# Keeping x and h of two token blocks in SBUF instead of passing them through DRAM, in a two-layer trunk step with expert retrieval

## The chip, the core and the metric

The kernel is one program on one core of a Trainium2 chip. Its engines are TensorE (PE, with its weight loads PEld), VectorE (DVE), ScalarE (ACT), GpSimd (POOL) and SyncE (SP); 16 DMA engines move data between DRAM and SBUF. The metric is the device time of one execution in microseconds (us).

## The reference, cut to what matters

There are 128 context tokens and 512 sample tokens of width 1024, and two layers. Each layer mixes the tokens of a group (layer 0: convolution and attention; layer 1: Fourier mixing and a gated convolution), adds the result to the residual x, and then retrieves experts for every token:

```
for l in (0, 1):
    hc, hs = modulate(xc, ...), modulate(xs, ...)          # norm "hT" of the kernel
    oc, o_s = mixer(hc), mixer(hs)
    xc, xs = xc + gate * oc, xs + gate * o_s
    hc, hs = modulate(xc, ...), modulate(xs, ...)          # norm "h2T": the h of this text
    xc, xs = xc + gate5 * peer(hc), xs + gate5 * peer(hs)
y = rms_norm(x, final_g)
```

In `peer` a token picks, for each of 8 heads, 16 of 16384 experts by scores `h @ wq` against keys. It takes the dot product of h with the 16 rows of table U (4 KB each, float32), and adds up the 16 rows of table V with those weights. So a block of 128 tokens reads 128 x 128 rows from U and as many from V.

## The kernel before, in words

The tokens are five blocks of 128 (context, then samples 0 to 3), in two layers: ten segments, 0 to 9, handled one after another. Segment 0 and 5 are the context block, 1 and 6 sample block 0. For each of its 128 steps a segment gathers 128 rows of U into `u_ring` and 128 rows of V into `v_ring` (`gather_u` L850, `gather_v` L860, on POOL's queue, 512 KB each). DVE makes a dot product with `h_cur` (L1762), and PE adds up the V rows into `ps_v` four steps at a time (L946). The rings hold 8 gathers each; POOL waits for the dot product or the sum that frees the place, so POOL, DVE and PE run in lockstep with the gathers.

The mixers and scores of later blocks are put between these steps: PE, ACT and DVE each have one written-out order of instructions, in which `rows(n)` stands for n retrieval steps, with counts from the table `RATES`. An engine that waits inside a mixer therefore also holds back the steps behind it. SP has its own written-out order, which loads weights into three slots `w_slots` (a load waits until PE has read the slot's last content) and does the transfers of this text. `plan_weights` gives the first 35 weight slices nine slots instead, of which slot 7 is the space of `h_next` and `x_seg`, and slot 8 that of `g_seg` and `t_seg`.

A mixer works part by part (`PARTS`). The parts of one block, (0, context), (0, sample, 0), (0, sample, 1), (1, context) and (1, sample, 0), end so: `mix_out` on DVE adds the output to `XM` (L2114); `norm` for "h2T" squares on ACT and scales on DVE (L1939 to L1942) into `h2_tile`; `turn_h` on PE transposes it; `scores` takes eight slices of wq with their keys (L426, L428), transposes the keys (PE L1231, copied out by ACT L1625), projects (PE L1029), and sends the scores to DRAM (`sc`). For the one-block sample parts `scores` uses `XM[:, 0]` as its scratch (`q_sb`, `ky_sb`, `stage`).

`XM` has four blocks, for the samples. The context block and sample block 0 both use `XM[:, 0]`, so their x goes to DRAM (`xa`, L714 in `out_end`) after the mixer, comes back into `x_seg` when the segment is near its end (L753), goes to DRAM again with the segment's result (`xb`, L760, layer 0 only), and comes back into `XM` for layer 1 (L664). Their h goes to DRAM (`hs`, L723 in `prep`) and comes back into `h_next` (L750), from which `take_h` copies it into `h_cur`. SP does all this in line: `out_end` holds the loads of wq until x is mixed, and `prep` holds the third slice of wq until h has reached DRAM. On the side of the engines, ACT's `scores` waits for the two stores where `XM[:, 0]` becomes scratch (the sample parts with q = 0), and DVE's `norm` of layer 1 waits for the store to `xa`, since it writes h over x. The core of it:

```
sp.wait_ge(S("x_mixed", l, g), 1)
sp.dma_start(xa[seg_of(l, g, 0)], XM[:, 0, :]).then_inc(S("xa_out", l, g), 16)
```

Of the kernel before, what the change touches and what calls it, by code (L numbers as in the profile page):

```python
# [12 lines left out]
P = 128  # L13
# [9 lines left out]
NW = 3  # L23
# [50 lines left out]
LOADED = (0, 1, 5, 6)  # L74
STORED = (0, 1, 5, 6, 7, 8, 9)
# [91 lines left out]
def plan_weights():  # L167
# [41 lines left out]
    for entry in order:  # L209
# [4 lines left out]
        slot = n % NWA if n < early else (n - early) % NW  # L214
# [7 lines left out]
def build(nc, T, outs):  # L222
# [4 lines left out]
    with ExitStack() as ctx:  # L227
# [11 lines left out]
        xa = dram("xa", [10, P, D])  # L239
        xb = dram("xb", [5, P, D])  # L240
        hs = dram("hs", [10, P, D])
# [71 lines left out]
        h_landed = sem("h_landed")  # L313
# [177 lines left out]
        def h2_tile(l, g, b):  # L491

            if g == SMP and b > 0:
                return CAT[:, b * D:(b + 1) * D]
            return CAT[:, D:2 * D] if l == 0 else XM[:, b, :]

        def x_home(seg):

            return x_seg if seg in LOADED else XM[:, (seg - 1) % 5, :]
# [34 lines left out]
        def q_sb(l, g, q, j):  # L534
            if beside_attention(l, g, q):
                return XM[:, 0, j * P:(j + 1) * P]
# [3 lines left out]
        def ky_sb(l, g, q):  # L540
            home = XM[:, 0, 256:512] if beside_attention(l, g, q) else AR[:, 768:1024]
            return home.rearrange("p (j k) -> p j k", j=2)

        def stage(l, g, q, j):
            if beside_attention(l, g, q):
                home = XM[:, 0, 512 + 256 * j:768 + 256 * j]
# [50 lines left out]
        def _(sp):  # L597
# [50 lines left out]
            def mix_in(l, g):  # L648
# [3 lines left out]
                x_in(l, g)  # L652
# [5 lines left out]
            def x_in(l, g, lo=0, hi=4):  # L658
                for b in range(lo, min(hi, 1 if (l, g) == (1, SMP) else len(BLOCKS[g]))):
                    if l == 1:  # L660
                        src = xb[BLOCKS[g][b]]
                    else:
                        src = T["x_prompt" if g == CTX else "x_sample"][0, b * P:(b + 1) * P, :]
                    sp.dma_start(XM[:, b, :], src).then_inc(S("xm_in", l, g), 16)  # L664
                if (l, g) == (1, CTX):
                    sp.dma_start(sw_raw, T["short_conv_w"][0]).then_inc(S("cw_in", l, g), 16)
# [40 lines left out]
            def out_in(l, g):  # L707
                gate_in(l, g)
                wout_in(l, g, 0)
                out_end(l, g)  # L710

            def out_end(l, g):
                sp.wait_ge(S("x_mixed", l, g), 1)
                sp.dma_start(xa[seg_of(l, g, 0)], XM[:, 0, :]).then_inc(S("xa_out", l, g), 16)  # L714

            def prep(l, g, q):

                for s in range(8):
                    load_weight(sp, ("wq", l, g, q, s), T["peer_wq"][l], s * WC,
                                extra=T["peer_keys"][l].rearrange("h j k d -> k (h j) d")[:, 2 * s:2 * s + 2, :])  # L720
                    if s == 1 and q == 0:
                        sp.wait_ge(S("h2_tok", l, g), 1)
                        sp.dma_start(hs[seg_of(l, g, 0)], h2_tile(l, g, 0)).then_inc(S("hs_out", l, g), 16)  # L723
# [1539 lines left out]
```

## Time and profile before

| | us |
|---|---|
| runs of the kernel before | 4144.16, 4133.09, 4139.40; median 4139.4 |
| the profiled execution | 4147.25 |
| its span in the trace | 4145.5 |

The profile is that of one execution; it took 4147.25 us, of which the span, from the first to the last instruction, is 4145.5 us. PE is busy for 2172.6 us of the span, DVE for 2682.9, ACT for 1090.7 and POOL, which only issues gathers, for 2445.6. The DMA engines moved 1565.25 MB. Time in a table below is in us from the start of the span; a DMA share is the mean busy share of the 16 DMA engines, and can read a little over 1. The granted clock of PE is a share of its full speed.

### The profile page before, as it was taken

What the parts mean: (1) busy time and instruction counts of PE and PEld (TensorE: products, weight loads), DVE (VectorE), ACT (ScalarE), POOL (GpSimd) and SP (SyncE); (2) the same over time, 40 slices, a digit from 0 to 9 for tenths busy, and PEclk for the clock granted to TensorE, in tenths of its full rate; (3) what the DMA queues carried; (4) which work ended last, traced back from release to release, by engine and by line L of the source; (5) the groups of instructions that cost most, each with busy time, mean ns of one, the idle gap of its engine ahead of it and who ended that gap; (6) DMA issues with size and microseconds to landing.
All of it is one profiled execution on the core that took longest, in us unless ns stands there. A gap on an engine that the chain in (4) does not pass through costs nothing.

```text
span 4145.5 us, 37058 instructions
## 1 busy us (share of the span) xinstructions
PE 2172.6 (52%) x10669; PEld 1009.0 (24%) x10669; DVE 2682.9 (65%) x6891; ACT 1090.7 (26%) x3658; POOL 2445.6 (59%) x2564
## 2 busy tenths in 40 slices
PE   5677666656667533334653588537933333333333
PEld 3444333342244200002430133414500000000000
DVE  3547847857776667676557655567476767776763
ACT  1222223323323222222232212222322222222221
POOL 0135445655556577775557555465577777777775
PEclk7788677776577756566875798768955556655567
DMA  9778999999999999999999999999999999999998
GB/s 331 257 284 317 340 330 363 404 393 406 361 347 382 404 408 409 409 408 381 373 397 408 379 362 365 375 407 364 344 408 410 409 409 407 409 404 405 405 407 319
DMA packets 524509, 1565.25 MB, mean 378 GB/s; under 512 B 48639, under 2 KB 172271, under 8 KB 524180
## 3 DMA queue, kind: packets, MB, share of 16 engines
q0 software_dynamic: 368640, 1342.34, 82.6%
q1 hardware_dynamic: 140846, 208.02, 14.1%
q10 hardware_dynamic: 14822, 12.53, 0.9%
q8 instruction: 87, 1.43, 0.1%
q14 instruction: 114, 0.93, 0.1%
HBM read 1548.58 MB, written 14.12 MB: 377 GB/s over the span
## 4 chain that ended last, share of the span: by engine, by line
DMA 32%; PE 19%; POOL 11%; DVE 10%; issue 7%; SPq 3%; ACT 2%; POOLq 0%; ACTq 0%; DVEq 0%
DMA v_ring<-in_peer_v_dram,idx_v 24%; PE ps_v L946 8%; POOL v_ring L860 8%; PE ps_box L1029 6%; DVE u_ring L1762 4%; DMA u_ring<-in_peer_u_dram,idx 4%; POOL u_ring L850 3%; DMA w_slots<-in_peer_keys_dram 2%; SPq L428 2%; PE ps_box L1217 1%; DVE HT L2023 1%; DMA w_slots<-in_w_out_odd_dram 1%; PE ps_box L1184 1%; PE ps_box L1165 1%; SPq L426 1%
## 5 line engine op out<-in xcount | busy, mean ns | idle before, releaser
L1762 DVE CUSTOM_DVE_ANT_0 u_ring<-u_ring,h_cur 128x1024 f32<-128x1024 f32 x1280 | 1531.8, 1217 | 656.9 <-DMA u_ring<-in_peer_u_dram,idx 648.7
L946 PE MATMUL ps_v<-v_ring,w_diag 128*32 128x512 f32 x5088 | 1004.2, 931 | 1475.1 <-DMA v_ring<-in_peer_v_dram,idx_v 1348.2
L850 POOL DMA_INDIRECT u_ring<-in_peer_u_dram,idx x1280 | 1218.6, 952 | 887.9 <-DVE act_v L1762 397.0
L860 POOL DMA_INDIRECT v_ring<-in_peer_v_dram,idx_v x1264 | 1211.8, 959 | 787.2 <-PE ps_v L946 446.3
L946 PEld LDWEIGHTS ps_v<-v_ring,w_diag 128*32 128x32 f32 x5088 | 194.5, 147 | 2181.8 <-issue 2065.7
L1346 ACT ACTIVATE w_v<-w_tok 32x4 f32<-32x4 f32 x1280 | 265.5, 207 | 695.3 <-DVE w_tok L1825 675.1
L1029 PE MATMUL ps_box<-HT,w_slots 128*128 128x128 f32 (+3 forms) x1696 | 428.5, 415 | 20.6 <-DMA w_slots<-in_w_in_odd_dram 13.2
L1029 PEld LDWEIGHTS ps_box<-HT,w_slots 128*128 128x128 f32 x1696 | 282.7, 211 | 175.3 <-issue 126.8
L1356 ACT ACTIVATE idx_v<-idx 32x4 uint32<-32x4 uint32 x1280 | 265.5, 207 | 217.0 <-PE ps_v L946 201.6
L1362 ACT ACT_TABLE_LOAD x79 | 101.4, 1283 | 361.0 <-DVE act_v L1762 353.2
L1771 DVE TENSOR_TENSOR w_diag<-w_v,eye 128x128 f32<-128x128 f32 x320 | 92.2, 288 | 144.4 <-ACT w_v L1346 128.7
L2023 DVE SCALAR_TENSOR_TENSOR HT<-AR,HT 128x128 f32<-128x128 f32 (+1 forms) x480 | 145.6, 379 | 0.1
L1029 PE MATMUL ps_box<-CAT,w_slots 128*128 128x128 f32 x768 | 116.8, 323 | 9.2 <-ACT XM L1625 8.4
L1029 PEld LDWEIGHTS ps_box<-CAT,w_slots 128*128 128x128 f32 x768 | 114.2, 239 | 14.2 <-ACT XM L1625 8.7
L1762 DVE DVE_READ_ACCUMULATOR2_ANT act_v<- 128x1 f32 x1280 | 105.4, 82 | 0.0
L1231 PE MATMUL ps_box<-ident,w_slots 128*128 128x128 f32 x112 | 29.3, 353 | 142.7 <-DMA w_slots<-in_peer_keys_dram 110.2
L1368 ACT ACT_TABLE_LOAD x79 | 101.4, 1283 | 1.8 <-ACT AR L1643 0.4
L1108 PE MATMUL ps_box<-AR,HT 128*128 128x64 f32 x336 | 61.1, 342 | 45.2 <-ACT HT L1555 43.7
L1825 DVE SCALAR_TENSOR_TENSOR w_tok<-gelu_v,ex_rec,ex 128x16 f32<-128x16 f32 x80 | 18.9, 236 | 101.5 <-issue 98.9
L1108 PEld LDWEIGHTS ps_box<-AR,HT 128*128 128x128 f32 x336 | 55.3, 250 | 91.8 <-issue 83.5
L1217 PE MATMUL ps_box<-w_slots,CAT 128*128 128x256 f32 x320 | 74.3, 392 | 2.9 <-ACT CAT L1585 2.9
L1629 ACT ACTIVATE AR<-ps_box 128x128 f32<-128x128 f32 (+2 forms) x64 | 22.8, 356 | 193.4 <-PE ps_box L1029 193.3
(216 smaller groups left out, 2275.1 us busy)
## 6 DMA issues: line engine op xcount, KB each, us to landing
w_slots<-in_peer_wq_dram SPq DMA_DIRECT2D x56, 1024.0 KB, 17.9
w_slots<-in_w_mod_dram SPq DMA_DIRECT2D x34, 1024.0 KB, 9.6
u_ring<-in_peer_u_dram,idx POOLq DMA_INDIRECT x1280, 12.5
v_ring<-in_peer_v_dram,idx_v POOLq DMA_INDIRECT x1272, 12.4
w_slots<-in_w_in_odd_dram SPq DMA_DIRECT2D x16, 1024.0 KB, 16.6
w_slots<-in_w_out_even_dram SPq DMA_DIRECT2D x12, 1024.0 KB, 11.3
w_slots<-in_w_out_odd_dram SPq DMA_DIRECT2D x12, 1024.0 KB, 31.4
v_ring<-in_w_mod_dram SPq DMA_DIRECT2D x11, 1024.0 KB, 13.4
```

Of the source, the lines that this page charges most:

```text
L850: pool.indirect_dma_start(out=u_ring[:, k % NU, :], out_offset=None, in_=u_rows, in_offset=bass.IndirectOffsetOnAxis(ap=idx[:, h % 2, k:k ...
L860: pool.indirect_dma_start(out=v_ring[:, k % NV, :], out_offset=None, in_=v_rows, in_offset=bass.IndirectOffsetOnAxis(ap=idx_v[:, h % 2, k: ...
L946: last = nc.tensor.matmul(ps_v[QUARTER * q:QUARTER * q + QUARTER, 512 * half:512 * half + 512], w_diag[:, c % GROUPS, q, :], ring[:, (r - ...
L1029: last = nc.tensor.matmul(out, w[:, c, col:col + P], h[:, c, :], start=(c == 0), stop=(c == DC - 1))
L1108: last = nc.tensor.matmul(box[:, 0:HD], prob_t[:, kb, :], v_t[:, kb, HD * (h // 4):HD * (h // 4) + HD], start=(kb == 0), stop=(kb == nk // ...
L1217: last = nc.tensor.matmul(box[:, 0:WC], cat(b)[:, c, :], w[:, c, :], start=(c == 0), stop=(c == 7))
L1346: last = nc.scalar.activation(dst, src, ACT.Copy)
L1356: last = nc.scalar.activation(dst, src, ACT.Copy)
L1362: nc.scalar.activation(gelu_v[:, h % 2, :], act_v[:, h % 2, :], ACT.Gelu_apprx_tanh).then_inc(gelu_done, 1)
L1368: nc.scalar.activation(ex[:, h % 4, :], fv[:, h % 2, :], ACT.Exp, bias=neg_max[:, h % 2:h % 2 + 1], accum_out=ex_sum[:, h % 4:h % 4 + 1]). ...
L1762: nc.vector.tensor_tensor_reduce(u_ring[:, k % NU, :], u_ring[:, k % NU, :], h_cur[:, :], 1.0, 0.0, ALU.mult, ALU.add, act_v[:, h % 2, k:k ...
L2023: ins = nc.vector.scalar_tensor_tensor(out[:, c, :], src, cw[:, c, j:j + 1], out[:, c, :], ALU.mult, ALU.add)
```

## The change

The x of the context block now stays in `x_seg` from its first mixer to its end, and that of sample block 0 in `XM[:, 0]`, like the x of the other sample blocks. The context mixer of layer 0 reads x from `XM[:, 0]`, where it is loaded, and writes the sum to `x_seg`; sample block 0 is loaded into `XM[:, 0]` afterwards, as before. The h of both blocks is written straight into `h_next`. With that `xa`, `hs` and `xb` are gone with all transfers to and from them, and so are SP's waits for those transfers, ACT's wait in `scores`, DVE's in `norm`, and the wait for the reload in front of the norms of layer 1. The scratch of the one-block sample scores moves from `XM[:, 0]` to `small(0)` and `small(1)`, 1024 columns of `AR`. The gate row of the segment (`g_seg`) is still loaded, by `load_gate`; in the context part of layer 0 this load moves from the second to the fifth slice of wq. The last of the early weight slices, the last of `w_out` for the context block, goes to slot 8 instead of 7, since DVE now writes `x_seg` while PE reads that slice.

```diff
-LOADED = (0, 1, 5, 6)
-STORED = (0, 1, 5, 6, 7, 8, 9)
+GATED = (0, 1, 5, 6)
+STORED = (5, 6, 7, 8, 9)
...
-        slot = n % NWA if n < early else (n - early) % NW
+        slot = NWA - 1 if n == early - 1 else n % NWA if n < early else (n - early) % NW
...
-        xa = dram("xa", [10, P, D])
-        xb = dram("xb", [5, P, D])
-        hs = dram("hs", [10, P, D])
...
         def h2_tile(l, g, b):
 
-            if g == SMP and b > 0:
-                return CAT[:, b * D:(b + 1) * D]
-            return CAT[:, D:2 * D] if l == 0 else XM[:, b, :]
+            return CAT[:, b * D:(b + 1) * D] if b else h_next
 
         def x_home(seg):
 
-            return x_seg if seg in LOADED else XM[:, (seg - 1) % 5, :]
+            return XM[:, seg % 5 - 1, :] if seg % 5 else x_seg
+
+        def x_rows(l, g, b, mixed):
+
+            return x_seg if g == CTX and (l or mixed) else XM[:, b, :]
...
-                return XM[:, 0, j * P:(j + 1) * P]
+                return small(0)[:, j * P:(j + 1) * P]
-            home = XM[:, 0, 256:512] if beside_attention(l, g, q) else AR[:, 768:1024]
+            home = small(0)[:, 256:512] if beside_attention(l, g, q) else AR[:, 768:1024]
-                home = XM[:, 0, 512 + 256 * j:768 + 256 * j]
+                home = small(1)[:, 256 * j:256 * j + 256]
...
-                x_in(l, g)
+                if g == CTX:
+                    sp.dma_start(sw_raw, T["short_conv_w"][0]).then_inc(S("cw_in", l, g), 16)
...
-            def x_in(l, g, lo=0, hi=4):
-                for b in range(lo, min(hi, 1 if (l, g) == (1, SMP) else len(BLOCKS[g]))):
-                    if l == 1:
-                        src = xb[BLOCKS[g][b]]
-                    else:
-                        src = T["x_prompt" if g == CTX else "x_sample"][0, b * P:(b + 1) * P, :]
-                    sp.dma_start(XM[:, b, :], src).then_inc(S("xm_in", l, g), 16)
-                if (l, g) == (1, CTX):
-                    sp.dma_start(sw_raw, T["short_conv_w"][0]).then_inc(S("cw_in", l, g), 16)
+            def x_in(g, lo=0, hi=4):
+                for b in range(lo, min(hi, len(BLOCKS[g]))):
+                    src = T["x_prompt" if g == CTX else "x_sample"][0, b * P:(b + 1) * P, :]
+                    sp.dma_start(XM[:, b, :], src).then_inc(S("xm_in", g), 16)
...
-                out_end(l, g)
-
-            def out_end(l, g):
-                sp.wait_ge(S("x_mixed", l, g), 1)
-                sp.dma_start(xa[seg_of(l, g, 0)], XM[:, 0, :]).then_inc(S("xa_out", l, g), 16)
...
-                    if s == 1 and q == 0:
+                    if s == 4 and (l, g) == (0, CTX):
                         sp.wait_ge(S("h2_tok", l, g), 1)
-                        sp.dma_start(hs[seg_of(l, g, 0)], h2_tile(l, g, 0)).then_inc(S("hs_out", l, g), 16)
-                        sp.wait_ge(S("hs_out", l, g), 16)
-                        sp.wait_ge(S("xa_out", l, g), 16)
-                        if (l, g) == (0, CTX):
-                            load_h(0)
-                            load_seg(0, 0, CTX)
-                        elif g == SMP:
-                            load_h(5 * l + 1)
-                    if s == 4 and (l, g) == (0, CTX):
                         bc_in(0, SMP)
-                        x_in(0, SMP, 0, 1)
+                        x_in(SMP, 0, 1)
+                        load_gate(0, CTX)
...
-            def load_h(seg):
-                n = LOADED.index(seg)
-                if n:
-                    sp.wait_ge(h_ready, LOADED[n - 1] + 1)
-                sp.dma_start(h_next[:, :], hs[seg]).then_inc(h_landed, 16)
-
-            def load_seg(seg, l, g):
-                sp.dma_start(x_seg[:, :], xa[seg]).then_inc(seg_landed, 16)
+            def load_gate(l, g):
                 sp.dma_start(g_seg[:, :], modrow[l, g, 5].partition_broadcast(P)).then_inc(seg_landed, 16)
 
-            def store_seg(seg, l):
-
-                if l == 0:
-                    wait(sp, x_new, seg + 1)
-                    sp.dma_start(xb[seg], x_seg[:, :]).then_inc(x_stored, 16)
-                else:
-                    wait(sp, y_new, seg - 4)
-                    dst = y_prompt[0] if seg == 5 else y_sample[0].rearrange("(b p) d -> b p d", p=P)[seg - 6]
-                    sp.dma_start(dst, t_seg[:, :]).then_inc(x_stored, 16)
+            def store_seg(seg):
+
+                wait(sp, y_new, seg - 4)
+                dst = y_prompt[0] if seg == 5 else y_sample[0].rearrange("(b p) d -> b p d", p=P)[seg - 6]
+                sp.dma_start(dst, t_seg[:, :]).then_inc(x_stored, 16)
...
-            out_end(0, CTX)
...
-            store_seg(0, 0)
-            load_seg(1, 0, SMP)
+            sp.wait_ge(x_new, 1)
+            load_gate(0, SMP)
...
-            store_seg(1, 0)
+            sp.wait_ge(x_new, 2)
...
-            load_h(5)
+            sp.wait_ge(S("h2_tok", 1, CTX), 1)
...
-                if seg in LOADED:
-                    act.wait_ge(h_landed, 16 * LOADED.index(seg) + 16)
-                    src = h_next
-                else:
-                    l, b = seg // 5, (seg - 1) % 5
-                    act.wait_ge(S("h2_tok", l, SMP), b + 1)
-                    src = h2_tile(l, SMP, b)
+                l, g, b = seg // 5, int(seg % 5 > 0), max(seg % 5 - 1, 0)
+                act.wait_ge(S("h2_tok", l, g), b + 1)
+                src = h2_tile(l, g, b)
...
-                if (l, g, q) == (1, SMP, None):
-                    act.wait_ge(S("xm_in", l, g), 16)
-                    act.wait_ge(x_new, hi + 1)
+                if q is None and l == 1:
+                    act.wait_ge(x_new, hi + g)
                 elif q is None:
-                    act.wait_ge(S("xm_in", l, g), 16 * hi)
+                    act.wait_ge(S("xm_in", g), 16 * hi)
...
-                if first == 0 and (g, q) == (SMP, 0):
-                    act.wait_ge(S("hs_out", l, g), 16)
-                    act.wait_ge(S("xa_out", l, g), 16)
...
-                    if l == 1 and q == 0:
-                        dve.wait_ge(S("xa_out", l, g), 16)
...
-                        last = nc.vector.tensor_tensor(XM[:, lo, at], XM[:, lo, at], small(half)[:, :], ALU.add)
+                        last = nc.vector.tensor_tensor(x_rows(l, g, lo, True)[:, at], x_rows(l, g, lo, False)[:, at], small(half)[:, :],
+                                                       ALU.add)
```

## Rows read from the trace of the kernel before

**Rows 1.** The page's head and its busy shares in 40 slices.

```profile
span 4145.5 us, 37058 instructions
...
DMA  9778999999999999999999999999999999999998
```

**Rows 2.** The page's DMA queues: packets, MB, share of 16 engines' span.

```profile
q0 software_dynamic: 368640, 1342.34, 82.6%
```

**Rows 3.** Windows: busy time per engine, PEclk, DMA share, GB/s.

```profile
550.00:580.00 30.00, 12.86 (x72) 9.25 (x71) 25.18 (x67) 5.44 (x11) 9.06 (x9) 0.66 0.88 308
890.00:920.00 30.00, 20.69 (x148) 16.09 (x147) 15.46 (x43) 11.99 (x45) 14.67 (x16) 0.84 1.03 387
2020.00:2050.00 30.00, 13.02 (x92) 9.50 (x81) 16.62 (x30) 8.75 (x16) 10.45 (x12) 0.72 0.93 343
2580.00:2610.00 30.00, 14.22 (x75) 9.84 (x74) 26.13 (x68) 4.58 (x8) 7.80 (x8) 0.66 0.89 314
3310.00:3730.00 420.00, 144.90 (x648) 27.22 (x640) 296.80 (x768) 102.28 (x377) 304.60 (x323) 0.59 1.03 407
```

**Rows 4.** DMA issues of the whole program: count, KB each, median us to landing.

```profile
xa<-XM SPq DMA_DIRECT2D x4, 512.0 KB, 4.2
seg_bufs<-hs SPq DMA_DIRECT2D x4, 512.0 KB, 3.6
seg_bufs<-xa SPq DMA_DIRECT2D x4, 512.0 KB, 6.8
...
hs<-CAT SPq DMA_DIRECT2D x2, 512.0 KB, 7.0
xb<-seg_bufs SPq DMA_DIRECT2D x2, 512.0 KB, 13.1
XM<-xb SPq DMA_DIRECT2D x2, 512.0 KB, 17.3
hs<-XM SPq DMA_DIRECT2D x2, 512.0 KB, 14.0
```

**Rows 5.** Who waited for the stores to hs, then to xa: us, times.

```profile
  ACT XM L1625: 25.5, 2
...
  DVE st L1939: 7.4, 2
```

**Rows 6.** Waits, 550 to 630 us: us in total, times, longest.

```profile
POOL v_ring L860 <- PE ps_v L946: 36.8, 3, 18.5
...
PE ps_box L1231 <- issue: 9.6, 1, 9.6
```

**Rows 7.** SP's timeline, 520 to 560 us: start, us, what is issued.

```profile
532.37 1.28 SPq L612 DMA_DIRECT2D modrow<-seg_bufs  x4
551.93 0.35 SPq L714 DMA_DIRECT2D xa<-XM  x1
552.33 0.43 SPq L426 DMA_DIRECT2D w_slots<-in_peer_wq_dram  x1
```

**Rows 8.** SP's timeline in the head, 120 to 260 us.

```profile
128.89 0.82 SPq L646 DMA_DIRECT2D BC<-modrow  x2
151.66 0.32 SPq L714 DMA_DIRECT2D xa<-XM  x1
...
164.68 0.43 SPq L426 DMA_DIRECT2D w_slots<-in_peer_wq_dram  x1
```

**Rows 9.** Windows of the head, columns as in rows 3.

```profile
130.00:150.00 20.00, 17.56 (x52) 9.39 (x52) 5.65 (x12) 5.81 (x9) 0.00 (x0) 0.88 0.14 51
150.00:165.00 15.00, 6.74 (x31) 6.17 (x31) 4.06 (x5) 4.41 (x7) 0.00 (x0) 0.67 0.75 238
165.00:230.00 65.00, 38.80 (x278) 36.03 (x278) 36.18 (x104) 16.07 (x57) 21.70 (x23) 0.81 1.05 379
230.00:420.00 190.00, 144.04 (x538) 82.60 (x536) 123.29 (x293) 56.70 (x160) 87.12 (x91) 0.82 0.79 294
```

**Rows 10.** Waits in the head, 150 to 240 us.

```profile
PE ps_box L1231 <- DMA w_slots<-in_peer_keys_dram: 21.2, 3, 11.7
```

**Rows 11.** PE on weights in seg_bufs: ns min/median/max, first and last start.

```profile
L977 PE MATMUL ps_v<-seg_bufs,cond_t x48: 587/632/635, 38.1 to 109.7; 128*2 128x256 f32 x48
...
L1184 PE MATMUL ps_box<-seg_bufs,CAT x8: 592/592/593, 146.6 to 149.6; 128*128 128x512 f32 x8
```

More of the change, by code:

```diff
@@ L312, in build @@
         diag_done = sem("diag_done")
-        h_landed = sem("h_landed")
         h_ready = sem("h_ready")
@@ L773, in _ @@
                 if (kind, s) == ("wmod", 2):
-                    x_in(0, CTX)
+                    x_in(CTX)
                 elif (kind, s) == ("wmod", 7):
@@ L783, in _ @@
             wout_in(0, CTX, 0)
-            x_in(0, SMP, 1, 4)
+            x_in(SMP, 1, 4)
             sp.wait_ge(S("mod_taken"), 6)
@@ L802, in _ @@
             later_out(0)
-            out_end(0, SMP)
             prep(0, SMP, 0)
@@ L827, in _ @@
             prep(1, CTX, 0)
-            load_h(5)
+            sp.wait_ge(S("h2_tok", 1, CTX), 1)
             mix_in(1, SMP)
             prep_end(1, CTX, 0)
-            odd_in(SMP, lambda: (sp.wait_ge(x_new, 5), load_seg(5, 1, CTX)))
+            odd_in(SMP, lambda: (sp.wait_ge(x_new, 5), load_gate(1, CTX)))
             out_in(1, SMP)
@@ L834, in _ @@
             final_in()
-            wout_in(1, SMP, 1, lambda: (store_seg(5, 1), load_seg(6, 1, SMP)))
+            wout_in(1, SMP, 1, lambda: (store_seg(5), load_gate(1, SMP)))
             prep(1, SMP, 1)
             for seg in range(6, 10):
-                store_seg(seg, 1)
+                store_seg(seg)
         @block.gpsimd
@@ L1455, in cw_sb @@
                 dst = cw if l == 0 else cw_odd
-                act.wait_ge(S("xm_in", l, g), 16 * len(BLOCKS[g]))
+                if l == 0:
+                    act.wait_ge(S("xm_in", g), 16)
                 give(nc.scalar.activation(dst, box[:, 0:4 * rows].rearrange("p (c r) -> p c r", c=4), ACT.Copy), ("cwT", l, g))
@@ L1475, in norm @@
                     junk = h_tile(b) if q is None else CAT[:, b * D:(b + 1) * D]
-                    chain(nc.scalar.activation(junk, XM[:, b, :], ACT.Square, accum_out=st[:, at + b:at + b + 1]))
+                    chain(nc.scalar.activation(junk, x_rows(l, g, b, q is not None), ACT.Square, accum_out=st[:, at + b:at + b + 1]))
                     nc.scalar.activation(st[:, at + 4 + b:at + 5 + b], st[:, at + b:at + b + 1], ACT.Sqrt, bias=eps[:, 0:1],
@@ L1831, in seg_end @@
                 x = x_home(seg)
-                if seg in LOADED:
-                    dve.wait_ge(seg_landed, 32 * LOADED.index(seg) + 32)
+                if seg in GATED:
+                    dve.wait_ge(seg_landed, 16 * GATED.index(seg) + 16)
                 if seg < 2:
@@ L1940, in norm @@
                     dst = h_tile(b) if name == "hT" else h2_tile(l, g, b)
-                    chain(nc.vector.scalar_tensor_tensor(dst, XM[:, b, :], r, BC[:, 0, :], ALU.mult, ALU.mult))
+                    chain(nc.vector.scalar_tensor_tensor(dst, x_rows(l, g, b, q is not None), r, BC[:, 0, :], ALU.mult, ALU.mult))
                     nc.vector.tensor_tensor(dst, dst, BC[:, 1, :], ALU.add).then_inc(S("h_tok" if name == "hT" else "h2_tok", l, g), 1)
```

## The prediction

> **What bounds the kernel now.** I read the page's head and its 40 slices first. From the fifth slice to the last but one, every digit of the DMA row is a 9 [rows 1]. The table of queues says who fills it: POOL's gathers take 82.6% of the 16 engines over the whole span, and move 1342.34 of the 1565.25 MB [rows 2]. The windows give the rate when only gathers run: 407 GB/s at a share of 1.03 [rows 3]. I take 1.03 as the reading of a full queue. So over most of the program the gathers advance as fast as the DMA engines serve them. The next gather waits for a place in a ring, the place for DVE or PE, and these for a gather that lands late because the engines are full. There, each byte less moves the end forward, and an engine's wait that leaves the queue full moves nothing.
>
> Two kinds of stretch are different. Around the "h2T" norms of single blocks the share falls to 0.88, 0.93 and 0.89 over 30 us each [rows 3]: there a wait in the mixer held back the steps behind it, and the rings ran dry. And in the head, up to 420 us, engine steps follow one another with the DMA engines partly idle [rows 9]. Because the three kinds pay differently, I cost the change by stretch.
>
> **What goes.** The table of DMA issues lists 4 + 4 + 4 + 2 + 2 + 2 + 2 = 20 transfers of 512 KB that touch `xa`, `hs` or `xb` [rows 4]. All 20 go, and no transfer of that size comes in their place. One is 524,288 bytes; at 407 GB/s [rows 3] it takes 1.29 us of all 16 engines. Its time to landing, up to a median of 17.3 us [rows 4], is mostly queueing behind gathers, and is only a price where somebody waits for it. The Trainium skill puts a constant of about 2 us on each DMA beside bytes / 436 GB/s ("DMA: Bandwidth & Descriptors", section "Anatomy of one DMA — SWDGE (gpsimd) path"); my estimate from that page is 3.2 us each and 64 us for 20, if all stood in a row. The queue that stays at 1.03 through such transfers [rows 3] speaks against counting that constant here, and the sum does without it.
>
> By place, the 20 are: 4 in the head, 8 in the three norm stretches, and 8 in full stretches (both ways of `xb`'s two transfers, three loads of `xa`, and one load of `hs`).
>
> *Full stretches.* The stretch from 890 us, with one store to `xb` and one load of `xa`, reads 1.03 [rows 3]; the others lie in slices with a 9 [rows 1]. 8 x 1.29 = **10.3 us**. Lower bound 0, if the freed engine time turns idle; upper bound the 10.3. I take the upper one, because the reading is that of the gathers alone. SP's waits on these transfers go too, but there SP only loads ahead, so they count for nothing beside a full queue; if that cover were gone, PE would wait for weights later on.
>
> *The three norm stretches.* In the first, x is mixed and SP then stores it and loads wq: the loads stand at 552.33 us although SP was done with its earlier work at 533.65 (532.37 + 1.28) [rows 7]. PE waits 9.6 us for the first slice, and ACT then for the store of h, in two of the stretches together 25.5 us [rows 5, 6]. Behind ACT's first copy stand its projections, behind those PE's next V sum, and POOL's next V gathers wait for that: 36.8 us in three times [rows 6]; the U gathers stand behind them in POOL's order. In layer 1 DVE waits 7.4 us in two times for the store of x [rows 5], with the transposes and the next dot products behind it. After the change none of these waits is left. The first two slices of wq are loaded while the mixer's product runs, and the third follows when the product is done.
>
> If the queue stays full, a stretch shortens by its idle share and by its transfers. Idle: (1.03 - 0.88) / 1.03 x 30 = 4.4 us, (1.03 - 0.93) / 1.03 x 30 = 2.9, (1.03 - 0.89) / 1.03 x 30 = 4.1, together 11.4 [rows 3]. Transfers: 3 + 2 + 3, 8 x 1.29 = 10.3. Together 21.7 us. I take three quarters, **16.3 us**: the norm itself, with its passes on ACT, DVE and PE, still stands between the steps, so some idle time stays. Lower bound 0, if a gap of the same size opens behind the norm; upper bound 32.9, if the waits of ACT and DVE (25.5 + 7.4) [rows 5] are given back one for one.
>
> *The head.* The engines are nearly idle from 130 to 150 us (0.14), at 0.75 up to 165, and full from 165 to 230 (1.05, 379 GB/s) [rows 9]. SP stands before the store of x from 129.71 (128.89 + 0.82) to 151.66, and loads the third slice of wq only at 164.68 [rows 8]. After the change the first three slices go out at about 130, into the idle time. Out of the full stretch go the loads of `hs` and `xa` (2 x 1.29) and that third slice: 1024 + 128 KB, 1.18 MB at 379 GB/s, 3.1 us. Together **5.7 us**. PE waits in this stretch 21.2 us for slices of wq [rows 10], so they do set its end; behind it, up to 420 us, the share is 0.79 [rows 9], so a shift is passed on by engine steps and is not eaten by a full queue. Lower bound 0; upper bound 8.3, with the two stores before 165 us (2 x 1.29).
>
> *What is added or moved, at nothing.* SP's new waits for h stand behind slices of wq that PE has read for scores, so behind h itself: the order excludes a stall of the loads for the next mixer, which are queued behind them. `take_h` now waits for DVE's h and no longer for a transfer made from it; this can only be earlier. `load_gate` moves by three slices of wq, but its row is first used at the end of segment 0. The last slice of `w_out` now waits for the modulation product on slot 8, the last on those buffers, which starts at 109.7 us at the latest, and behind it on SP stand loads of sample x and the modulation rows; PE first reads that slice at 146.6 [rows 11], over 30 us for 1 MB. If that cover went, the mixer's end would wait for the landing. The scratch in `AR` has the same shapes as that in `XM`; the mixer's last use of it is finished before h exists. No row shows a price for another address, so I take 0; a loss could only be a wait that the code doesn't contain.
>
> **Sum.** 10.3 + 16.3 + 5.7 = 32.3 us. The profiled execution took 4147.25 us (span 4145.5 and 1.75 around it), so 4115.0 in its terms. It is 7.85 us above the median of the runs, so I forecast 4107 us for the median.
>
> **The rivals.** *Hidden.* The full share is a symptom of the lockstep and not its cause: some engine step is always due next, and freed DMA time turns idle. For it: DVE and POOL are busy over much of the span, and the waits that go are short. Against it: in 3310 to 3730 us DVE is busy 296.8 of 420 us (71%) and POOL, which only issues, 73%, beside a queue at 1.03 [rows 3]. Gain, only some of the 10.3 and of the waits: about 8 us, 4131.
>
> *In a row.* Each wait that goes is passed on whole to the end: 10.3 + 32.9 + 8.3 = 51.5 us, 4088. For it: POOL did stand still for those waits [rows 6]. Against it: the queue was full for part of each stretch, and what was queued must be moved all the same.
>
> *Slower: weights in front of gathers.* Three slices of wq now start earlier, in each of the three norm stretches, while gathers are in flight. If weights and gathers share the engines by turns, the gathers on which the mixer's last V sums wait come later: 3 x 3 x 1.18 MB at 407 GB/s = 26.1 us. With only the 10.3 of the full stretches against it, that is 15.8 us slower, 4155. It decides from the point where over 22.7 of the 26.1 us are not given back afterwards. Against it: the bytes are the same, and a gather that waits behind a slice is followed by one that doesn't. The Trainium skill says that each DMA engine goes round its queues packet by packet ("DMA: Bandwidth & Descriptors", section "Queues, rings and completion order"); by that rule an early slice does take time from the gathers beside it, and no row here separates the two.
>
> **How the numbers follow.** About 0.3% (12.4 us) is what a measurement of this kernel can tell from no change. Forecast (gain of 18 to 42 us) 0.60; in a row or near it 0.12; hidden (0 to 18 us) 0.20, half of it over 12.4 us; slower 0.08, one part of it within 0.3%. Faster 0.60 + 0.12 + 0.10 = 0.82, same 0.10 + 0.01 = 0.11, slower 0.07. The range goes from the row case, 4088, to a gain of 9.4 us, 4130: it leaves out half of hidden, slower, and little at the lower end.
>
> **What would show it.** The issues of [rows 4] are gone, and the DMA total is about 10.5 MB lower. SP loads wq right behind its earlier work in all four places. ACT's and DVE's waits of [rows 5] are gone, and POOL's V gathers pause for less around the three norms; the shares there rise, or the same idle time stands in a shorter stretch. The head's end and the first segment's come some 6 us earlier. The gather rate alone stays at 407 GB/s. I am wrong if segments take as long as before with a lower DMA share (hidden), or if POOL pauses longer at the ends of the mixers with wq in flight (slower).

## The result, and the profile after

| | before | after |
|---|---|---|
| median of the runs | 4139.4 us | 4104.27 us (4098.49 to 4115.0) |
| ratio to before | 1 | 0.9918, 95% interval 0.9898 to 0.9938 |
| profiled execution | 4147.25 us | 4104.3 us, span 4102.5 |

The kernel is 35 us faster; 32.3 were forecast (4107 us). The total came out nearly right, but its terms did not: the head gave nothing that the runs can show, the three norm stretches gave half as much again as forecast in the profiles, and a part of the two profiles' difference lies in a stretch from which the change removes nothing.

The page of the kernel after, head, DMA slices, DMA total and the gathers' queue, answers to [rows 1, 2]:

```profile
span 4102.5 us, 37030 instructions
...
DMA  9678999999999999999999999999999999999998
...
DMA packets 521628, 1554.75 MB, mean 379 GB/s; under 512 B 48319, under 2 KB 171951, under 8 KB 521300
...
q0 software_dynamic: 368640, 1342.34, 83.5%
```

The total is 10.5 MB lower (20 x 524,288 bytes), and the gathers move the same bytes in a shorter span. The windows of the kernel after, at the places of [rows 3] (the norm stretches lie 10 to 30 us earlier by now); last two columns DMA share and GB/s:

```profile
540.00:570.00 30.00, 21.36 (x107) 12.81 (x106) 20.09 (x55) 6.90 (x18) 12.15 (x12) 0.78 1.02 366
881.00:908.00 27.00, 19.88 (x143) 15.45 (x146) 15.66 (x43) 11.84 (x44) 14.86 (x16) 0.88 1.04 398
1993.00:2023.00 30.00, 14.27 (x82) 9.00 (x81) 19.03 (x33) 8.38 (x15) 15.00 (x16) 0.74 1.04 394
2550.00:2580.00 30.00, 22.77 (x160) 18.53 (x161) 24.31 (x66) 7.82 (x21) 16.94 (x17) 0.83 1.06 385
3268.00:3688.00 420.00, 141.90 (x644) 27.26 (x640) 296.75 (x765) 101.89 (x375) 305.24 (x324) 0.61 1.03 407
```

Gathers alone still run at 407 GB/s. The three norm stretches went from 0.88, 0.93 and 0.89 to 1.02, 1.04 and 1.06: in these windows all idle time is gone, not three quarters. SP's timeline of the kernel after in the first stretch answers to [rows 7] (start, us, what is issued):

```profile
530.87 1.19 SPq L610 DMA_DIRECT2D modrow<-seg_bufs  x4
534.73 0.40 SPq L422 DMA_DIRECT2D w_slots<-in_peer_wq_dram  x1
...
543.49 0.37 SPq L422 DMA_DIRECT2D w_slots<-in_peer_wq_dram  x1
...
548.97 0.37 SPq L422 DMA_DIRECT2D w_slots<-in_peer_wq_dram  x1
...
567.16 0.37 SPq L422 DMA_DIRECT2D w_slots<-in_peer_wq_dram  x1
```

The first slice of wq goes out at 534.73 and not at 552.33. What ACT's first copies of the score stages waited for in the kernel after (us, times) answers to [rows 5]:

```profile
  PE ps_box L1199: 123.5, 40
  ACT AR L1604: 2.4, 6
```

No DMA stands there any more. POOL's waits for V sums, which were to shrink too, hardly do: from 540 to 620 us (us, times, longest; [rows 6] had 36.8 and 18.5) they read

```profile
POOL v_ring L828 <- PE ps_v L914: 33.0, 4, 18.3
```

On SP and ACT each step so far is seen as forecast. In the head it is not. Its windows in the kernel after, which answer to [rows 9], then SP's timeline and PE's wait for wq, which answer to [rows 8, 10]:

```profile
130.00:150.00 20.00, 17.91 (x52) 9.47 (x52) 5.20 (x8) 5.84 (x10) 0.00 (x0) 0.92 0.63 206
150.00:165.00 15.00, 8.26 (x42) 7.86 (x43) 2.67 (x3) 4.38 (x7) 0.00 (x0) 0.66 0.00 1
165.00:228.00 63.00, 38.30 (x259) 35.46 (x259) 36.11 (x104) 16.08 (x57) 21.69 (x23) 0.79 0.99 362
228.00:420.00 192.00, 145.05 (x545) 83.41 (x543) 124.47 (x295) 57.09 (x161) 87.12 (x91) 0.81 0.79 292
```

```profile
127.89 0.43 SPq L422 DMA_DIRECT2D w_slots<-in_peer_wq_dram  x1
128.36 0.58 SPq L424 DMA_DIRECT2D w_slots<-in_peer_keys_dram  x1
128.99 0.77 SPq L422 DMA_DIRECT2D w_slots<-in_peer_wq_dram  x1
...
133.63 0.69 SPq L422 DMA_DIRECT2D w_slots<-in_peer_wq_dram  x1
134.36 2.67 SPq L424 DMA_DIRECT2D w_slots<-in_peer_keys_dram  x1
165.24 0.37 SPq L422 DMA_DIRECT2D w_slots<-in_peer_wq_dram  x1
...
195.53 2.95 SPq L422 DMA_DIRECT2D w_slots<-in_peer_wq_dram  x1
198.53 12.09 SPq L424 DMA_DIRECT2D w_slots<-in_peer_keys_dram  x1
```

```profile
PE ps_box L1199 <- DMA w_slots<-in_peer_keys_dram: 20.9, 3, 10.6
```

Three slices are issued by 137 us (134.36 + 2.67), but the fourth waits for a free buffer until 165.24, and the idle time of the DMA engines only moves from before 150 us to after it (share 0.00). PE waits 20.9 us for wq, as before (21.2). The last slices still start behind the first segment's gathers; SP is held 12.09 us by the issue of one 128 KB load of keys there, where the first one took 0.58.

To see where time goes, I took from the traces when DVE's 1280 dot products start (128 to a segment), and compared stretches between the same two of them. The kernel before and the kernel after were each profiled twice; the other columns are the experiments below (e3 and e4: 8 and 32 transfers in the full stretches; e5 and e10: SP's order, with both waits and with the first alone; e9: the norm stretches' bytes; e12: order and all bytes together; e6: before without ACT's wait; e11 and e7: the head, in before and in after; e8: SP's wait for a store):

```
us                    before    2nd  after    2nd     e3     e4     e5    e10     e9    e12     e6    e11     e7     e8
to the first dot       187.9  189.5  185.6  186.4  189.0  185.6  185.3  184.6  185.6  189.5  189.3  183.9  186.0  189.1
seg 0, 0-96            381.4  375.8  382.2  384.3  385.9  384.3  384.4  384.3  384.4  382.7  376.0  375.2  384.9  385.8
seg 0, 96-128  norm 1  138.9  137.6  131.0  131.0  130.8  131.0  134.4  134.4  132.5  137.5  141.3  134.6  128.2  128.4
seg 1, 0-96            323.3  323.1  320.8  320.8  321.4  331.4  321.4  324.6  319.4  320.9  323.2  323.1  319.9  323.4
seg 1, 96-128          104.6  104.5   94.3   94.2   96.9   93.9   93.7   90.6  100.1   97.3  101.1  100.2  104.6   96.9
seg 2, 0-124           375.1  375.2  373.0  372.9  374.9  382.6  372.1  372.4  370.5  375.2  375.4  373.1  372.0  370.8
to seg 4, 32           443.2  443.3  444.3  442.6  443.5  443.0  443.2  442.8  442.5  443.4  442.9  443.1  443.1  444.0
to seg 5, 0    norm 2  318.8  320.2  310.7  310.4  313.0  320.3  314.1  315.1  313.0  316.1  319.7  319.0  309.8  310.8
seg 5          norm 3  442.8  444.4  432.1  430.2  435.7  431.9  437.6  440.3  441.1  445.0  442.3  444.8  430.6  434.7
seg 6 to 9            1376.1 1376.9 1375.7 1376.7 1378.3 1382.8 1376.7 1375.7 1376.7 1377.1 1376.0 1377.2 1376.8 1376.0
last dot              4092.2 4090.6 4049.6 4049.5 4069.4 4086.8 4062.9 4064.8 4065.7 4084.6 4087.2 4074.1 4055.8 4059.9
```

Between the means of the two pairs, the three rows with a norm give 7.2, 8.9 and 12.4 us, the two rows with `xb` (segment 1 up to 96, segment 2) 2.4 and 2.2, the way to the first dot product 2.7, and segment 0 up to 96 takes 4.6 back. One more row, segment 1 from 96 to 128, gives 10.3 us, and the change removes nothing there. These sum to 41.5 in the profiles, where the medians of the runs differ by 35: a single profile has some 10 us of its own. The traces also tell bytes from idle time. Counted against a full share of 1.03, the DMA engines' idle time up to the last dot product is 190 and 187 us in the two profiles of before and 173 in both of after. So of the 41.5 us some 15 are idle time that went, and the other 26 are the bytes of the 20 transfers (10.5 MB at 407 GB/s).

### The profile page after: what moved, and what is told of

It is laid out like the page before. It is cut to its first block, busy times and chain, and to the rows that moved or that the text cites. A ratio compares the mean times of both kernels' runs of the same rounds, so it can differ in the third digit from the quotient of the medians.

```text
span 4102.5 us, 37030 instructions
## 1 busy us (share of the span) xinstructions
PE 2168.1 (53%) x10669; PEld 1009.6 (25%) x10669; DVE 2682.2 (65%) x6891; ACT 1091.3 (27%) x3658; POOL 2444.3 (60%) x2564
## 4 chain that ended last, share of the span: by engine, by line
DMA 32%; PE 21%; POOL 12%; DVE 11%; issue 8%; SPq 3%; ACT 3%; POOLq 0%; ACTq 0%; DVEq 0%
DMA v_ring<-in_peer_v_dram,idx_v 23%; PE ps_v L914 9%; POOL v_ring L828 8%; PE ps_box L997 6%; DVE u_ring L1723 4%; DMA u_ring<-in_peer_u_dram,idx 3%; DMA w_slots<-in_peer_keys_dram 3%; POOL u_ring L818 3%; SPq L424 2%; DVE HT L1982 1%; PE ps_box L1185 1%; PE ps_box L1152 1%; DMA w_slots<-in_w_out_odd_dram 1%; SPq L422 1%; PE ps_box L1133 1%
## 5 line engine op out<-in xcount | busy, mean ns | idle before, releaser
L1590 ACT ACTIVATE AR<-ps_box 128x128 f32<-128x128 f32 (+2 forms) x112 | 36.0, 322 | 285.1 <-PE ps_box L997 284.8
```

## The experiments

Medians of 5 to 12 runs each, with ratios to runs of the kernel before on the same chip; 0.001 is 4.1 us. The difference of two such ratios is uncertain by 7 to 10 us, by their 95% intervals. (The one repeated profile of before comes first.)

**Both kernels again.** No edit.

> The kernel before, unchanged, for a second profile. In the first pair of profiles the kernel of after gains 10.3 us between its dot products 96 and 127 of segment 1 (1031 to 1136 us), where the change removes nothing. Theory: that step belongs to the one profiled execution of before (TensorE at its low clock there, and the execution above all timed runs), so in this profile the stretch is about 10 us shorter, the execution ends near 4137 us, and the other steps (the three norm stretches, the stretch from 895 us) stand where they stood within 2 us. Rival: the step is the change's (SP loads the modulation weights 30 us earlier after it), so it stands here again, with an end near 4147 us.

Measured: 4144.57 us; the stretch took 104.5 us, as in the first profile (104.6). The theory fell: this was no accident of one execution. Nor did all other places stand within 2 us: segment 0 up to dot product 96 took 375.8 us and not 381.4.

> The kernel after, unchanged: the base for the runs beside it. Theory and rivals alike: about 4104 us, 0.992 of before, and dot products within 2 us of the first profile at each place, if the places of a profile can be trusted to 2 us.

Measured: 4102.71 us, 0.9913 (0.9898 to 0.9928). The places of its dot products agree with the first profile's within 5.1 us, not 2. This run and its ratio are the base for what follows.

**Bytes in the full stretches.**

```diff
+            def put_back(at, tile):
+                for n in range(N):
+                    sp.dma_start(spare[N * at + n], tile).then_inc(S("put", at), 16)
...
             sp.wait_ge(x_new, 1)
+            put_back(0, x_seg)
+            put_back(1, x_seg)
             load_gate(0, SMP)
```

and so at the six other places; N is 1, then 4. Further on SP waits for these stores to land, but no such wait shows in the two traces.

> After, with 8 transfers of 512 KB put back as bytes alone in the full stretches, at SP's places of before; nobody waits for one soon. They are all stores to DRAM, while of the eight that the change removed there six were loads; no part of the result is changed. Theory (a full queue pays for bytes): 8 x 1.29 = 10.3 us slower than after, about 4114 us, in steps of 1.3 to 2.6 us behind each place. Rival hidden (the queue is only a symptom): under 2 us slower. Rival in a row (a transfer costs what was waited for it): no wait is put back, so under 2 us too, and the eight gained by SP's waits alone.

Measured: 4120.44 us, 0.9948 (0.9935 to 0.9962), which is 14.5 us slower than after (0.0035 x 4139).

> After, with 32 transfers of 512 KB put back as bytes in the full stretches, four at each of the eight places; nobody waits for one soon. Theory (a full queue pays for bytes): 32 x 1.29 = 41 us slower than after, about 4144 us. Rival (the run with 8 was 14 us slower against 10.3 forecast, so a transfer costs more than its bytes, 1.6 to 2.2 us each): 52 to 70 us, 4155 to 4173 us. Rival hidden: under 8 us.

Measured: 4138.65 us, 0.9998 (0.9988 to 1.0007): 35 us (0.0085 x 4139) for 32 transfers, 1.1 us each with an uncertainty of 0.2. In the table, four rows grow by 10.6, 9.7, 9.8 and 6.6 us where 8, 8, 8 and 4 transfers stand, 1.2 to 1.6 each; the row of segment 5, with the other 4, grows by 0.8. "Hidden" falls: bytes that nobody waits for move the end. The price is near the 1.29 us that the bytes take at 407 GB/s, and the higher one read from 8 transfers isn't borne out. The Trainium skill has a constant of about 2 us per transfer, fitted for transfers that GpSimd issues ("DMA: Bandwidth & Descriptors", section "Anatomy of one DMA — SWDGE (gpsimd) path"). The prediction's estimate from it, 3.2 us each, makes 102 us for 32 in a row. These 32 are issued by SP, and the 35 us do not agree with it.

**SP's order in the three norm stretches.**

```diff
             def prep(l, g, q):
+                if q == 0 and (l, g) != (0, CTX):
+                    sp.wait_ge(S("x_mixed", l, g), 1)
                 for s in range(8):
                     load_weight(sp, ("wq", l, g, q, s), ...)
+                    if s == 1 and q == 0 and (l, g) != (0, CTX):
+                        sp.wait_ge(S("h2_tok", l, g), 1)
```

> After, with SP's order of before in the three norm stretches, without transfers: SP waits for the mixed x before the first slice of wq, and for h behind the second. Theory (the gain of 24.6 us there came from idle time of the queue that SP's late loads made, and from 8 transfers of 1.29 us): of the part without the transfers, 14.3 us, most comes back, 8 to 14 us slower than after, about 4115 us, and the share of the three stretches falls below 0.97. Rival (the waits of ACT and DVE for the stores made the idle time, and the loads were covered): under 4 us slower, the share stays above 1.0.

Measured: 4123.12 us, 0.9967 (0.9953 to 0.9981): 22 us slower by the ratios (uncertain by 8), at or above the upper end of the theory's 8 to 14; its one profile shows 13.3 us in the rows of the norms.

The second run has the first wait alone:

> After, with only the first half of SP's order of before in the three norm stretches: SP waits for the mixed x before the first slice of wq, and not for h behind the second. Theory (PE stands at the norm's end for the first slice, rows 6): it gives back nearly all that both waits gave back, 14 to 20 us slower than after. Rival (the third slice's late load, which holds PE later, is what costs): under 5 us.

Measured: 4123.89 us, 0.9965 (0.9953 to 0.9977), as with both waits. So the first slices are what counts, not the third. PE in the first stretch, the kernel after (start, us, operation, idle before and its releaser):

```profile
556.09 1.97 PE L990 MATMUL ps_box<-ident,seg_bufs 128*128 128x128 f32 x8 [7.15 <-DVE seg_bufs L1901]
559.17 0.69 PE L1199 MATMUL ps_box<-ident,w_slots 128*128 128x128 f32 x2 [1.11 <-ACT CAT L1466]
```

and in the run with the first wait alone:

```profile
557.21 1.97 PE L992 MATMUL ps_box<-ident,seg_bufs 128*128 128x128 f32 x8 [7.14 <-DVE seg_bufs L1903]
563.70 0.66 PE L1201 MATMUL ps_box<-ident,w_slots 128*128 128x128 f32 x2 [4.51 <-issue]
```

After its transposes of h, PE goes on at once where wq is there, and stands 4.51 us where SP waited for x. That run's window from 540 us has a share of 0.95 where the kernel after has 1.02:

```profile
540.00:570.00 30.00, 18.34 (x76) 9.61 (x75) 19.38 (x56) 6.81 (x19) 9.48 (x10) 0.72 0.95 339
```

**ACT's wait alone.** The scratch of before moves to `small(0)` and `small(1)`, as in the change, and with it goes

```diff
             def scores(l, g, q, first=0, end=8):
-                if first == 0 and (g, q) == (SMP, 0):
-                    act.wait_ge(S("hs_out", l, g), 16)
-                    act.wait_ge(S("xa_out", l, g), 16)
```

> Before, with only the scratch of the one-block score stages moved from XM's first row to AR, so that ACT no longer waits for the stores of h and x before its first copy; all 20 transfers, SP's order and DVE's wait stay. After the run with SP's order alone, which gave back about 12 of the 24.6 us in the three norm stretches, theory: SP's late loads of wq hold the stretch for half of it, and ACT's wait (25.5 us in two of them) for a part that shows only when it ends last; 3 to 10 us faster than before, about 4132 us, in the first and third stretch. Rival in a row: 20 us or more faster, 4118 us or less. Rival (ACT's wait was covered by the late loads): under 2 us. The step at segment 1's dot products 96 to 127, where TensorE stood at 0.50 in both profiles of before and at 0.7 in four of after's family: if it is a matter of when things meet, it may fall either way here.

Measured: 4142.15 us, 1.0005 (0.9996 to 1.0014): nothing; the rival that the wait was covered holds. What covered the wait is seen on PE and ACT in the first stretch. Before:

```profile
569.17 0.66 PE L1231 MATMUL ps_box<-ident,w_slots 128*128 128x128 f32 x2 [9.61 <-issue]
569.63 3.62 PE L1029 MATMUL ps_box<-CAT,w_slots 128*128 128x128 f32 x16
573.18 2.84 PE L946 MATMUL ps_v<-v_ring,w_diag 128*32 128x512 f32 x16
575.95 2.05 PE L1029 MATMUL ps_box<-CAT,w_slots 128*128 128x128 f32 x16
...
573.55 0.38 ACT L1625 ACTIVATE XM<-ps_box 128x256 f32<-128x256 f32 x1 [12.93 <-DMA hs<-CAT]
```

Without ACT's wait:

```profile
564.10 0.66 PE L1231 MATMUL ps_box<-ident,w_slots 128*128 128x128 f32 x2 [8.51 <-issue]
564.56 3.62 PE L1029 MATMUL ps_box<-CAT,w_slots 128*128 128x128 f32 x16
568.11 2.67 PE L946 MATMUL ps_v<-v_ring,w_diag 128*32 128x512 f32 x16
570.71 2.05 PE L1029 MATMUL ps_box<-CAT,w_slots 128*128 128x128 f32 x16
...
564.80 0.38 ACT L1622 ACTIVATE AR<-ps_box 128x256 f32<-128x256 f32 x1 [8.15 <-PE ps_box L1231]
```

From PE's first transpose of keys to its second projection it is 6.78 us with the wait (575.95 - 569.17) and 6.61 without. In this stretch PE did not stand for ACT: it had a projection and a V sum to do. ACT's 12.93 us became 8.15 of waiting for PE, which waits for wq. In the third stretch PE did stand for ACT's copy, before:

```profile
2603.95 3.78 PE L1029 MATMUL ps_box<-CAT,w_slots 128*128 128x128 f32 x16 [8.45 <-ACT XM L1625]
```

Without ACT's wait it gets on to the third slice of wq and stands there, since SP issues that slice only when h has landed in DRAM:

```profile
2614.95 0.69 PE L1231 MATMUL ps_box<-ident,w_slots 128*128 128x128 f32 x2 [11.71 <-DMA w_slots<-in_peer_keys_dram]
```

So in both stretches SP's late loads held PE as well, and the wait that went was covered or replaced by one for wq.

**The norm stretches' bytes alone**, 3, 2 and 3 stores behind wq's fifth slice:

```diff
+                    if s == 4 and q == 0 and (l, g) != (0, CTX):
+                        sp.wait_ge(S("x_mixed", l, g), 1)
+                        sp.wait_ge(S("h2_tok", l, g), 1)
+                        for n in range(2 if g == CTX else 3):
+                            tile = h_next if n else x_rows(l, g, 0, True)
+                            sp.dma_start(spare[3 * (mixer(l, g) - 1) + n], tile).then_inc(S("put", l, g), 16)
...
```

(SP waits for these stores behind the eighth slice.)

> After, with the 8 transfers of the three norm stretches (3, 2 and 3) put back as bytes alone, all as stores, behind wq's fifth slice, where x and h are ready; nobody waits for one soon. Theory (the gain there is SP's order, of which the run with the order alone gave back 3.4, 7.4 and 6.6 us by the dot products, and bytes): 8 x 1.15 us, by the run with 32 transfers (36 us), so 9 us slower than after, about 4112 us. Rival (half of the gain there came from the waits of ACT and DVE, and the queue had room for the bytes): under 3 us.

Measured: 4121.04 us, 0.9948 (0.9929 to 0.9968), 14.5 us slower, uncertain by 10; 13.8 us in the rows of the norms, 9.9 of them in the third, where three transfers stand, and 3.9 in the other two, with five. That is 1.7 us a transfer and more than the theory's 9 us in all, but the uncertainty takes in both, so that a transfer costs more here than its bytes is not shown. In the third stretch the wq slices behind the stores come later, and the DMA engines turn partly idle. Window over it in this run, and from 2550 us in the kernel after:

```profile
2565.00:2645.00 80.00, 57.00 (x394) 46.22 (x397) 41.76 (x120) 20.90 (x77) 34.39 (x37) 0.82 0.95 352
```

```profile
2550.00:2630.00 80.00, 54.67 (x400) 43.28 (x404) 48.90 (x133) 24.29 (x82) 42.35 (x44) 0.86 1.05 380
```

**Order and all these bytes together:** the order run's two waits, with the stores at SP's old places in the norm stretches, and the 8 of the full stretches.

> After, with three put-backs at once: SP's order of before in the three norm stretches (both waits), the 8 transfers there at SP's places of before and the 8 in the full stretches, all 16 as stores. Not put back: every wait for a store to land (SP's, ACT's, DVE's), the scratch in XM, and the head. Alone, the three gave back 22, 14 and 14.5 us by the ratios, 50 together, where the whole change is 36. Theory (order and bytes are the whole change, and overlap): 32 to 38 us slower than after, about 4137 to 4141 us, within 0.2% of before. Rival (waits for landing hold a part of it): under 28 us, 4131 us or less. Rival (they add up): 45 us or more, above before.

Measured: 4139.59 us, 0.9993 (0.9984 to 1.0001): before again, 33 us slower than after. So SP's order and 16 transfers are the change, as far as the 7 us of uncertainty tell, and all the waits for a store to land, on SP, ACT and DVE, are worth nothing that can be seen beside them. Alone, the parts gave 22, 14.5 and 14.5, or 51; that they overlap is likely, but 18 us with an uncertainty of 17 barely show it.

**The head, from both sides.** After with `sp.wait_ge(S("x_mixed", l, g), 1)` ahead of the head's first slice and the wait for h behind the second; then before with `out_end(0, CTX)` moved behind the second slice.

> After, with SP's order of before in the head alone: SP waits for the mixed x before the first slice of wq, and for h behind the second; no transfer is put back. The prediction gave the head 5.7 us, 3.1 of them for the third slice that starts early; the first two profiles show some 2 us, and two profiles of one kernel differ there by 2 to 4 us. Theory (the head's end is set by slices 4 to 8, which wait for a free buffer and then behind gathers): under 2 us slower than after, and PE's wait for wq there stays at 21 us. Rival (the prediction's step): 3 us or more slower.

Measured: 4106.9 us, 0.9922 (0.9908 to 0.9935), 4 us slower, which is inside the intervals; PE's wait there, against 20.9 in the kernel after:

```profile
PE ps_box L1203 <- DMA w_slots<-in_peer_keys_dram: 22.2, 3, 10.7
```

> Before, with all 20 transfers and all its waits, but in the head alone the stores of x and h stand behind the second slice of wq, so that the first two slices load early; the mirror of the run that put the head's order back into after. Theory (the head is worth under 2 us): 4139 us, within 0.1% of before. The step at segment 1's dot products 96 to 127 (104.5 us in before's two profiles and in after with the head's order of before, 94 to 97 us in the other profiles of after's family): if only when things meet decides it, an edit in the head may move it here too, to about 94 us, with nothing changed near it. Rival (the change's transfers or waits in segment 0 and 1 decide it): 104 us here.

Measured: 4138.66 us, 0.9998 (0.9986 to 1.001). The first dot product starts at 183.9 us, 4 to 6 us earlier than in before, and the median does not move. (The profiled execution, 4128.71 us, is the fastest of this run's 12, so the early end of its column in the table is not the run's.) The stretch of segment 1 from 96 to 128 moved to 100.2 us, between the two.

**SP's wait for a store** at the end of segment 0, in after:

```diff
             sp.wait_ge(x_new, 1)
+            sp.dma_start(spare[0], x_seg).then_inc(S("put", 0), 16)
+            sp.wait_ge(S("put", 0), 16)
             load_gate(0, SMP)
```

> After, with one store of 512 KB at the end of segment 0 and SP waiting for it to land before the gate row and the modulation weights of the third part, as in before. Theory: this wait makes those weights some 20 us late, TensorE then comes to segment 1's last heads at the low clock (0.50 in both profiles of before, 0.7 in four of after's family), and the step of 10 us between dot products 96 and 127 of segment 1 comes back; with the store's own bytes 11 to 12 us slower than after. Rival (the clock in that stretch depends on how the whole program lies in time, not on this wait): only 1.3 us for the bytes and some 3 us beside the wait, TensorE at 0.7 in the stretch.

Measured: 4106.16 us, 0.9914 (0.9901 to 0.9927), no different from after; the stretch from 96 to 128 took 96.9 us. This wait is not what made the step of 10 us.

**That step** lies where TensorE's granted clock differs. Windows over its first 12 dot products and over its other 20 (the column before DMA share is the clock), in before's second profile and in after, then over the first 12 in after with the head's order of before:

```profile
1026.10:1063.60 37.50, 17.99 (x83) 7.79 (x87) 24.12 (x51) 6.86 (x27) 18.25 (x19) 0.50 1.04 398
1063.60:1130.50 66.90, 45.77 (x191) 21.41 (x183) 56.15 (x155) 24.81 (x73) 42.30 (x45) 0.63 0.92 339
```

```profile
1019.60:1051.70 32.10, 13.70 (x83) 5.32 (x87) 24.15 (x51) 6.88 (x28) 18.47 (x19) 0.71 1.04 399
1051.70:1113.90 62.20, 37.57 (x191) 17.00 (x183) 56.17 (x156) 24.80 (x73) 40.47 (x43) 0.75 0.96 370
```

```profile
1018.90:1056.70 37.80, 18.03 (x83) 7.83 (x87) 24.24 (x51) 6.89 (x28) 18.27 (x19) 0.50 1.04 396
```

The same 83 products take 18.0 us of PE at 0.50 (its 1.2 GHz level throughout) and 13.7 where the clock stands at 2.4 GHz for part of the time. But the length of the first 12 is not PE's: the queue is full in all three windows (1.04), and 37.5 us at 398 GB/s are 14.9 MB where 32.1 us at 399 are 12.8. These 5.4 us are bytes that the kernel after moves before or behind these dot products, and no loss by themselves. In the other 20 the bytes are nearly alike (66.9 x 339 GB/s is 22.7 MB, 62.2 x 370 is 23.0), the share is 0.92 against 0.96, and PE is busy for 45.8 us against 37.6: these 4.7 us go with the clock. Whether the low clock made PE late or PE's waits lowered the clock is not shown. After an edit 850 us earlier, in the head, the low clock is back in the one profile taken; other kernels read 90.6 to 101.1 us, with bytes or without. What decides it here stays open, and so does how often it falls which way in the timed runs: the run with the low clock in its profile was 4 us slower in its median, not 10.

## Why the prediction was right in sum and wrong in its terms

**Full stretches, 10.3 us: right in kind.** Freed bytes are paid for, at 1.1 us a transfer by the run with 32: 8.8 us. "Hidden" (the share as a mere symptom) is refuted.

**The three norm stretches, 16.3 us: mis-sized.** The rows of the table with norms give 28.6 us; less three transfers that belong to full stretches (3.3), 25.3. The step that failed is "I take three quarters". With the loads early all idle time of the three windows goes, and the share stands at 1.02 to 1.06. And the "if the queue stays full" sum of 21.7 was no upper bound of this, because its windows of 30 us left idle time out. In the third stretch the 28 us up to the window, and the same dot products after, read

```profile
2553.50:2581.60 28.10, 25.78 (x80) 9.99 (x78) 7.66 (x13) 7.59 (x34) 10.09 (x11) 0.94 0.92 366
```

```profile
2521.70:2549.50 27.80, 25.47 (x79) 9.81 (x77) 7.75 (x14) 7.24 (x34) 9.73 (x11) 0.94 1.03 403
```

which is (1.03 - 0.92) / 1.03 x 28.1 = 3.0 us more of idle time that went. Order 13.3 and bytes 13.8 by the profiles sum to 27.1. PE's wait for the first slice, with which the prediction's chain begins, was right; its next link, ACT's wait for the store (25.5 us), was worth nothing by itself, because PE did not need ACT in the first stretch and in the third stood for wq once that wait was gone. That POOL's V pauses shorten is not borne out in the first stretch: the longest is 18.3 us after and was 18.5.

**The head, 5.7 us: the step failed.** "The first three slices go out at about 130, into the idle time" is true, and useless: the fourth waits for a buffer, and PE's 21.2 us are for the last slices, behind gathers, and stay (20.9). The way to the first dot product is 2.7 us shorter, but "a shift is passed on by engine steps" is not seen either: in the profiles of after it is gone by dot product 96. In the mirror run's profile it is still there (183.9 + 375.2 = 559.1 us, against 569.3 and 565.3 in before), but that run's median is that of before. Some of the lost lead goes with TensorE's clock: the 8 dot products from 72 on took 38.3 us at 0.76 to 0.77 in before's second profile, and 42.2 us at 0.62 to 0.68 in its first and in both of after. What takes the rest stays open. The two runs on the head, uncertain by 8 and by 5 us, do not exclude the 3.1 us that were forecast for the third slice; the trace shows only that PE's wait did not fall.

**What was in no term:** the step of 10 us in the profiles. Added up, 8.8 + 25.3 with nothing for the head is 34 us, which is the 35 of the medians without any of it; but the interval of the ratio (8 us either way) doesn't exclude some. That the forecast sum came out is partly luck: the 5.7 too much for the head and the 9.0 too little for the norms (25.3 - 16.3) mostly cancel.

**The rivals.** *In a row* is too high (51.5 us against 35) and has its mechanism wrong: the waits for a landing, given back one for one, were worth nothing that the runs can show. *Slower* has the sign wrong: holding the slices back, with the same bytes, cost 22 us.

## What to carry to other kernels

When two engines are late at one place, find which one the next step needs before adding up waits: remove one wait alone and see whether the other takes its place. Order the loads of the next stage by when their buffer is free and not by when their neighbours in the program are ready; here a queue position, with no byte removed, was worth as much as eight transfers of 512 KB or more (22 us against 14.5, 13.3 against 13.8 in the profiles). And profile an unchanged kernel twice before explaining a step in one place, count the bytes that were moved in it, then change something far away: a step that comes and goes with that is not the edit's.

## What was not expected of the hardware

Issuing one 128 KB load of keys held SP for 12 us beside gathers (rows above), so the loads behind it could not start. In the one profile taken after an edit 850 us earlier, the granted clock at the start of a stretch was 0.50 and not 0.71, and the stretch took 104.6 us and not 94.3, with the same instructions in it; which followed from which is not shown.
